# Differential attention: the next head's projections in the first four of five steps, its turning in the fifth

### Which function is being tuned?

```python
q = rms_norm(q.reshape(bsz, n, DA_HEADS, 2, DA_DQK), lp['da_qn_g'])
k = rms_norm(k.reshape(bsz, n, DA_HEADS, 2, DA_DQK), lp['da_kn_g'])
if rope is not None:
    q = apply_axial_rope(q, rope[0], rope[1])
    k = apply_axial_rope(k, rope[0], rope[1])
...
s = jnp.einsum('bhcqd,bhckd->bhcqk', qblk, k).astype(jnp.float32) * scale
p = jax.nn.softmax(s, axis=-1)
a = p[:, :, 0] - lam * p[:, :, 1]
return jnp.einsum('bhqk,bhkv->bhqv', a.astype(v.dtype), v)
...
o = rms_norm(jnp.transpose(o, (0, 2, 1, 3)), lp['da_subln_g']) * (1.0 - lam_init)
```

### What was edited?

The next head's projections move: tiles 0 and 1 are projected in the first step, tiles 2, 3 and 4 in the second to fourth. The fifth step holds the transposes of the next head's queries and keys instead, and its first scores. ScalarE now copies both the values and the queries and keys out of the bank, which is free when that is done (`v_ready`). The gain is multiplied into the cosines and sines once per layer (`turned`), so one multiplication less is made per tile and the sines take four instructions instead of two. The outputs of a head are held in two buffers, and its norms and transposes back are done within the first two steps of the next head.

```diff
@@ -882,7 +882,8 @@
         mx = sb("da_mx", [P, 2, 2])
         den = sb("da_den", [P, 2, 2])
         rec = sb("da_rec", [P, 2, 3])
-        o = sb("da_o", [P, NT, P])
+        o = sb("da_o", [P, 2, NT, P])
+        turned = sb("da_turned", [P, 2, 4, 2, DQK])
         lam = sb("da_lam", [P, 2 * DQK])
         lam2 = sb("da_lam2", [P, 6])
         power = sb("da_power", [P, NT])
@@ -899,6 +900,14 @@
                 lane(v.tensor_tensor(lam2[:, 4:5], lam2[:, 3:4], lam2[:, 2:3], ALU.subtract))
                 lane(v.tensor_tensor(lam2[:, 4:5], lam2[:, 4:5], cs("lam")[:, 0:1], ALU.subtract))
                 lane(v.tensor_tensor(lam2[:, 5:6], cs("subln"), cs("lam")[:, 1:2], ALU.mult))
+                gain = cs("qk_gain").rearrange("p (q d) -> p q d", q=2)
+                cos, sin = (g.c[n].rearrange("p (t d) -> p t d", t=4) for n in ("cos", "sin"))
+                for q in range(2):
+                    lane(v.tensor_tensor(turned[:, 0, :, q], cos, gain[:, q].unsqueeze(1).to_broadcast([P, 4, DQK]), ALU.mult), wait=False)
+                    parts = lambda a: a.rearrange("p t (x w e) -> p t x w e", x=2, w=2)
+                    for w_ in range(2):
+                        swapped = gain[:, q].rearrange("p (x w e) -> p x w e", x=2, w=2)[:, :, 1 - w_].unsqueeze(1).to_broadcast([P, 4, 2, 16])
+                        lane(v.tensor_tensor(parts(turned[:, 1, :, q])[:, :, :, w_], parts(sin)[:, :, :, w_], swapped, ALU.mult), wait=q and w_)
 
             @block.scalar
             def _(act):
@@ -955,10 +964,12 @@
                 for t in range(NT):
                     token_norms(0, t)
                 for h in range(H):
+                    if h:
+                        value_norms(h - 1)
                     if h + 1 < H:
                         for t in range(NT):
                             token_norms(h + 1, t)
-                    value_norms(h)
+                value_norms(H - 1)
 
             @block.tensor
             def _(pe):
@@ -968,7 +979,9 @@
                             arrived = pe.snap(l * (16 * H) + h * 16 + 16)
                             pe.wait_ge(g.w_da_loaded, arrived)
                         elif h:
-                            pe.wait_ge(st.ss_ready, NT * h + t)
+                            pe.wait_ge(st.v_ready, NT * h + t)
+                        if h and t == 0:
+                            pe.wait_ge(st.kT_taken, 2 * h)
                     for k in range(4 * part, 4 * part + 4):
                         m = nc.tensor.matmul(g.ps[:, bank_of(h, t), 0:3 * P], g.hT[:, k, tile(t)], w[:, k, :], start=k == 0, stop=k == KB - 1)
                     if part:
@@ -977,10 +990,11 @@
                 def turn(h):
                     for t in range(NT):
                         pe.wait_ge(st.qk_ready, NT * h + t + 1)
+                        if t == 0:
+                            pe.wait_ge(st.v_ready, NT * (h + 1))
                         if h and t == 0:
-                            pe.wait_ge(st.probT_taken, NT * h)
-                            pe.wait_ge(st.o_taken, NT * h)
-                            pe.wait_ge(st.ss_ready, NT * (h + 1))
+                            pe.wait_ge(st.probT_taken, NT * h - 1)
+                            pe.wait_ge(st.o_taken, NT * h - 1)
                         q, k = (qk[:, h % 2, t, 2 * i:2 * i + 2].rearrange("p m d -> p (m d)") for i in range(2))
                         nc.tensor.transpose(g.ps[:, 5, tile(t)] if t < 4 else g.ps[:, 6, 0:P], q, g.c["ident"])
                         m = nc.tensor.transpose(g.ps[:, 7, tile(t - 1)] if t else g.ps[:, 6, P:2 * P], k, g.c["ident"])
@@ -1005,11 +1019,9 @@
 
                 def turn_back(h):
                     pe.wait_ge(st.on_ready, h + 1)
-                    pe.wait_ge(st.probT_taken, NT * (h + 1))
-                    if h + 1 < H:
-                        pe.wait_ge(st.qT_taken, 2 * h + 4)
+                    pe.wait_ge(st.probT_taken, NT * (h + 1) + int(h + 1 < H))
                     for t in range(NT):
-                        i = nc.tensor.transpose(g.ps[:, 4 + t // 4, (t % 4) * P:(t % 4 + 1) * P], o[:, t], g.c["ident"])
+                        i = nc.tensor.transpose(g.ps[:, 4 + t // 4, (t % 4) * P:(t % 4 + 1) * P], o[:, h % 2, t], g.c["ident"])
                     i.then_inc(st.yT_ready, 1)
 
                 for t in range(NT):
@@ -1023,28 +1035,37 @@
                     if t + 1 < NT:
                         scores(T + 1)
                     if h + 1 < H:
-                        project(h + 1, t, 0)
-                    if h and t == 0:
+                        if t == 0:
+                            project(h + 1, 0, 0)
+                            project(h + 1, 0, 1)
+                        elif t + 1 < NT:
+                            project(h + 1, t + 1, 0)
+                        else:
+                            turn(h + 1)
+                    if h and t == 1:
                         turn_back(h - 1)
                     pe.wait_ge(st.comb_ready, T + 1)
                     if T:
                         pe.wait_ge(st.probT_taken, T)
-                    if h and t == 0:
+                    if h and t == 1:
                         pe.wait_ge(st.yT_taken, 2 * h)
                     for b in range(nb):
                         i = nc.tensor.transpose(g.ps[:, 4 + b // 4, (b % 4) * P:(b % 4 + 1) * P], prob[:, T % 2, 0, tile(b)], g.c["ident"])
                     i.then_inc(st.probT_ready, 1)
                     if h + 1 < H:
-                        project(h + 1, t, 1)
+                        if t == 0:
+                            project(h + 1, 1, 0)
+                            project(h + 1, 1, 1)
+                        elif t + 1 < NT:
+                            project(h + 1, t + 1, 1)
+                        else:
+                            scores(T + 1)
                     pe.wait_ge(st.probT_taken, T + 1)
                     if T:
                         pe.wait_ge(st.o_taken, T)
                     for b in range(nb):
                         i = nc.tensor.matmul(g.ps[:, 6, 0:P], probT[:, b], val[:, h % 2, 0 if t == 0 else b + 1], start=b == 0, stop=b == nb - 1)
                     i.then_inc(st.o_ready, 1)
-                    if t == NT - 1 and h + 1 < H:
-                        turn(h + 1)
-                        scores(T + 1)
                 turn_back(H - 1)
 
             @block.scalar
@@ -1056,7 +1077,9 @@
                     act.wait_ge(st.proj_ready, NT * h + t + 1)
                     if h >= 2 and t == 0:
                         act.wait_ge(st.v_stored, 16 * (h - 1))
-                    lane(s.copy(val[:, h % 2, t], g.ps[:, bank_of(h, t), 2 * P:3 * P]), st.v_ready)
+                        act.wait_ge(st.k_stored, 16 * (h - 1))
+                    lane(s.copy(val[:, h % 2, t], g.ps[:, bank_of(h, t), 2 * P:3 * P]), wait=False)
+                    lane(s.copy(qk[:, h % 2, t].rearrange("p m d -> p (m d)"), g.ps[:, bank_of(h, t), 0:2 * P]), st.v_ready)
 
                 def queries(h):
                     act.wait_ge(st.qkT_ready, h + 1)
@@ -1080,21 +1103,22 @@
                 for T in range(H * NT):
                     h, t = T // NT, T % NT
                     nk = keys(T)
+                    if h + 1 < H and t == 0:
+                        values(h + 1, 0)
+                    if h + 1 < H and t + 1 == NT:
+                        queries(h + 1)
                     act.wait_ge(st.probT_ready, T + 1)
                     if T:
                         act.wait_ge(st.o_ready, T)
                     lane(s.copy(probT[:].rearrange("p b q -> p (b q)")[:, 0:nk], g.ps[:, 4:6, :].rearrange("p b n -> p (b n)")[:, 0:nk]), st.probT_taken)
-                    if t + 1 < NT:
+                    if t + 1 < NT or h + 1 < H:
                         exponents(T + 1)
+                    if h + 1 < H and t + 1 < NT:
+                        values(h + 1, t + 1)
                     act.wait_ge(st.o_ready, T + 1)
-                    if h and t == 0:
-                        act.wait_ge(st.yT_ready, h)
-                    lane(s.activation(o[:, t], g.ps[:, 6, 0:P], ACT.Copy, scale=rec[:, T % 2, 0:1]), st.o_taken)
-                    if h + 1 < H:
-                        values(h + 1, t)
-                        if t == NT - 1:
-                            queries(h + 1)
-                            exponents(T + 1)
+                    if h >= 2 and t == 0:
+                        act.wait_ge(st.yT_ready, h - 1)
+                    lane(s.activation(o[:, h % 2, t], g.ps[:, 6, 0:P], ACT.Copy, scale=rec[:, T % 2, 0:1]), st.o_taken)
 
             @block.vector
             def _(dve):
@@ -1105,11 +1129,6 @@
                 def token_sums(h, t):
                     four = slice(4 * t, 4 * t + 4)
                     dve.wait_ge(st.v_ready, NT * h + t + 1)
-                    if h >= 2 and t == 0:
-                        dve.wait_ge(st.k_stored, 16 * (h - 1))
-                    if h:
```

(55 more changed lines are left out.)

### Where does the old version spend its time?

How to read it: one execution, slowest core, us unless ns; L and a number is a source line. 1 busy time by engine, 2 the same in 40 slices (tenths; PEclk the granted TensorE clock), 3 DMA queues, 4 the chain that set the end, 5 groups by cost and what they waited for, 6 DMA issues and landing times. The chain is left out here.

```text
span 4531.9 us, 81404 instructions
## 1 busy us (share of the span) xinstructions
PE 3915.0 (86%) x34256; PEld 2607.9 (58%) x34256; DVE 1662.6 (37%) x3896; ACT 971.0 (21%) x2266; POOL 223.7 (5%) x226
## 2 busy tenths in 40 slices
PE   5886779999879978999968777799998799699998
PEld 3674446777778843444346644467777787334443
DVE  1445535555532232111124545455555322311111
ACT  2221223333321110000022212233333211100000
POOL 0001100000000000111100011000000000011110
PEclk8998889999989978999979989799999899799999
DMA  5400000000022137999853010000000221389997
GB/s 209 175 6 34 17 31 19 19 17 3 3 100 71 68 162 272 399 393 397 313 211 139 4 34 32 18 17 19 18 3 3 105 70 63 162 309 394 394 398 301
DMA packets 86965, 612.23 MB, mean 135 GB/s; under 512 B 14132, under 2 KB 26420, under 8 KB 52292
## 3 DMA queue, kind: packets, MB, share of 16 engines
q1 hardware_dynamic: 74308, 583.88, 32.8%
q0 software_dynamic: 12288, 23.07, 2.3%
HBM read 581.19 MB, written 30.97 MB: 135 GB/s over the span
## 5 line engine op out<-in xcount | busy, mean ns | idle before, releaser
L2510 PE MATMUL ps<-expert_w,expert_xT 128*64 128x512 f32 x2048 | 459.0, 601 | 3.2 <-DVE expert_xT L2599 3.2
L2510 PEld LDWEIGHTS ps<-expert_w,expert_xT 128*64 128x64 f32 x2048 | 142.6, 138 | 289.0 <-issue 285.3
L1269 PE MATMUL ps<-merge_h_high,merge_w_high 128*128 128x320 f32 x768 | 261.1, 340 | 19.6 <-DVE merge_h_low L1333 19.6
L973 PE MATMUL ps<-w_da,hT 128*128 128x384 f32 x640 | 236.2, 520 | 40.8 <-DVE da_stat L1114 30.7
L1270 PE MATMUL ps<-merge_h_low,merge_w_high 128*128 128x320 f32 x768 | 238.9, 311 | 0.0
L1271 PE MATMUL ps<-merge_h_high,merge_w_low 128*128 128x320 f32 x768 | 238.7, 311 | 0.0
L2515 PE MATMUL ps<-expert_w,expert_xT 128*32 128x256 f32 x4096 | 234.3, 380 | 0.0
L2510 PE MATMUL ps<-expert_w,expert_hT_l 128*64 128x512 f32 x1024 | 226.8, 595 | 0.5 <-ACT expert_hT_l L2584 0.5
L1276 PE MATMUL ps<-yT,merge_w 128*128 128x320 f32 x768 | 222.1, 432 | 0.0
L1587 PE MATMUL ps<-hT,w_rw 128*128 128x320 f32 x640 | 212.2, 459 | 0.6
L2515 PEld LDWEIGHTS ps<-expert_w,expert_xT 128*32 128x32 f32 x4096 | 126.5, 110 | 129.0 <-issue 52.1
(11 more groups left out here) (424 smaller groups left out, 7108.4 us busy)
## 6 DMA issues: line engine op xcount, KB each, us to landing
expert_w<-in_w_expert SPq DMA_DIRECT2D x192, 2048.0 KB, 18.2
w_mod_ring<-in_w_mod SPq DMA_DIRECT2D x32, 1024.0 KB, 7.3
merge_w<-in_w_merge SPq DMA_DIRECT2D x48, 512.0 KB, 3.7
w_mod_first<-in_w_mod SPq DMA_DIRECT2D x8, 2048.0 KB, 14.6
w_ml<-in_w_ml SPq DMA_DIRECT2D x6, 2048.0 KB, 7.8
w_da<-in_w_da SPq DMA_DIRECT2D x8, 1536.0 KB, 6.6
w_rw<-in_w_rw SPq DMA_DIRECT2D x8, 1536.0 KB, 6.4
merge_w<-in_w_merge SPq DMA_DIRECT2D x48, 256.0 KB, 3.9
```

The lines of the kernel that those rows point to most:

```text
L973: m = nc.tensor.matmul(g.ps[:, bank_of(h, t), 0:3 * P], g.hT[:, k, tile(t)], w[:, k, :], start=k == 0, stop=k == KB - 1)
L1269: nc.tensor.matmul(bank, high[:, k], xh, start=q == 0 and k == 0, stop=False)
L2510: m = mm(g.ps[64 * n:64 * n + 64, bank, :], lhs, w[:, j, kk, 512 * n:512 * n + 512], start=first, stop=last)
```

### What were the times without the change?

| | us |
|---|---|
| time, median of three runs (lowest, highest) | 4537.6 (4534.05, 4546.19) |
| profiled execution, time | 4534.05 |
| profiled execution, span | 4531.9 |
| TensorE busy in the span | 3915.0 (86%) |
| VectorE busy in the span | 1662.6 (37%) |
| ScalarE busy in the span | 971.0 (21%) |
| 355.5 to 570 us, most of the first attention stage: TensorE / VectorE / ScalarE busy | 167.22 / 111.92 / 45.94 of 214.5 |

### What was predicted before the run?

TensorE was taken to bound the kernel, idling where it waits on VectorE. About 5 us for each of six boundaries, 30 us, less 4 us for new products, net about 25 us, gave 4512 us, range 4494 to 4530.

### Faster or slower?

Faster: a run takes 0.88% less time than it did.

The changed kernel took 4500.10 us in the median (4488.95 to 4519.27, 8 runs), the kernel before 4541.82 us (4533.58 to 4552.18, 8 runs). The ratio is 0.9912, 95% interval 0.989 to 0.9934: 41.7 us, or 0.9%, faster. The eight executions of the changed kernel lie in two groups, 4489 to 4495 us and 4505 to 4519 us, so its median is a value between them.

A forecast was written before the change was run, and what follows sets the result against it.

The forecast's parts named there:

- the step that failed: Projections' wait for the bank within the steps: ScalarE emptying it removes nearly all of 5.1 us a head.
- 4.6 us for the bank: Gain at each of six boundaries from the bank's wait: nearly all of 5.1 us goes, 0.5 us left for the second tile.
- 1.7 us for the boundary itself: Boundary again 15 to 16 us, but with the fifth step's combination and transposes within it: about 1.7 us out of the head.
- -1.3 us for the previous head's finishing: Finishing the previous head now stands ahead of the combination, so its wait of 1.4 us grows by about 1.3 us.
- Combined probabilities where no finishing stands ahead: Steps wait 4.5 us for the combined probabilities, 1.5 us a head; no gain from this in the sum.
- The boundary's length from the end of the last projection: Head boundary, from the last projection: again 15 to 16 us, with the fifth step's rotation chain staying.
- The six products per layer that fold the gain: Six new products at each layer's start cost 1.3 to 2.6 us each layer, 4 us in all.
- The other side: Fifth step's turn holds TensorE uncovered until keys are copied: 8 us more a head, six times, gives 4560 us; slower 0.06.

### Why the time was about right and its cause was not

**Outcome and main cause.** The forecast was 4512 us with a range of 4494 to 4530; the change took 4500.1 us, 41.7 us less than before. The main cause is the place of ScalarE's copy of the next head's projection in its own list: ahead of the copy of the step's output instead of behind it. With only that moved in the old kernel, its two attention stages fell by 37.6 us, of 43.2 us with the whole change. With only that undone in the changed kernel, they rose by 28.9 us. Moved ahead, the copy starts 0.3 to 0.5 us after the start of the step's product instead of 1.8 us, because it no longer stands behind ScalarE's wait for that product. VectorE's sums, the turning (scaling and rotating the next head's queries and keys) and then the combination of the two softmaxes into probabilities start with it. In the old kernel this shows in the projections' wait for the one PSUM bank that they all go through, 15.3 us in the first layer before and 3.1 us with the copy moved. In the changed kernel, where that wait is small anyway, undoing it shows in TensorE's waits for the combined probabilities, which rose from 9.9 to 18.9 us in each layer.

**Who empties the bank: the step that failed.** The forecast put nearly all of the projections' wait for their bank, 5.1 us a head, down to ScalarE emptying it instead of VectorE. Its size was right: 15.3 us for three heads before, 1.7 us after. Its cause was not. With that handover alone the wait for the bank fell to 3.3 us, but the wait for the combined probabilities rose from 4.5 to 11.8 us, and the two stages gained only 10.0 us. With the copy moved ahead and VectorE still emptying the bank, its wait fell as far, to 3.1 us, and the stages gained 37.6 us. Here a wait that was removed at one end of a chain of three engines came back in large part at the next place where TensorE meets the chain, as the chain itself did not start earlier. That the time came into the range is therefore partly luck: the forecast did not name the part of the change that brought most of it.

**The sum: a term left out and one too small.** For each of six head boundaries (from one head's last steps to the next head's first) the forecast added 4.6 us for the bank, 1.7 us for the boundary itself and -1.3 us for the previous head's finishing: 5 us. By the stage times it was 7.7 us: 43.2 us, and 1.4 us in each layer that the stage lost ahead of its first scores (39.8 to 41.2 us in the first), over six. TensorE's waits behind the first scores, over three boundaries in the first layer and the same within 0.1 us in the second, show where the difference lies:

- The bank: 15.3 to 1.7 us, 4.5 us a boundary, as forecast.
- Combined probabilities where no finishing stands ahead: 6.4 to 1.9 us, 1.5 us a boundary. The forecast named this wait, 1.5 us a head, but put its fall at nothing, without a reason. They are gone in all steps but the last head's last.
- The boundary (the next head's transposes and first scores, and the fifth step's transposes held up behind them; the first head's own scores are counted in both): 27.7 to 20.3 us, 2.4 us instead of 1.7. The turning starts 2.1 us after the start of the product ahead of it instead of 3.5 us, which the forecast had not counted, and a tile's turning took 2.06 us instead of 2.37 us with the gain folded into the tables. The boundary's length from the end of the last projection was forecast at 15 to 16 us and was 14.3 us.
- The finishing: 4.2 to 8.0 us, 1.3 us a boundary more, as forecast.

That is some 7.2 of the 7.7 us, and the 2.7 us that the forecast lacked, six times, are about the 16 us between the forecast gain of 25 to 26 us and the measured 41.7 us.

**The parts that the change is named after.** Moving the projections into the first four steps, turning within the fifth, later value norms and the folded gain added only 1.4 us in both stages beyond the two changes to ScalarE's copy (that it takes queries and keys too, and that it stands ahead of the output). They have to go together: with the projections moved and the turning left behind the fifth step's product, the stages took 26.0 us longer than with the change, since TensorE then sat idle for 4.2 us in the fifth step, while VectorE turned a tile ahead of the combination.

**Costs that were forecast.** The wait for the combination behind the previous head's finishing was to grow by 1.3 us from 1.4 us; it was 2.68 us, so that is right. The six products per layer that fold the gain were to cost 1.3 to 2.6 us; from the stage's first VectorE instruction to the first projection, 2.6 us became 4.3 us, so 1.7 us, right as well.

**The other side.** The way to a slower kernel was an uncovered wait of 8 us more a head in the fifth step. TensorE's waits there, for the turning and at last for the copies of queries and keys, were 0.6, 1.4, 1.6 and 2.1 us, 5.7 us in all. The waits between the fifth step's product and the next head's first projection had been 2.3, 1.4, 1.7, 1.5 and 1.2 us before, 8.1 us. So the waits there grew shorter and not longer.

**What stays open.** The kernel outside attention took from 3985 to 4009 us in the profiles, with no edit there. A granted clock at 1.2 GHz in five stretches of the stage behind the first attention, where another execution of the same kernel kept 2.4 GHz, goes with a difference of 18 us between the two, from the end of one attention stage to the start of the next. Why the clock fell in some executions and not in others was not tried. For that reason the 9.4 us by which the median of the old kernel with only the copy moved lies under the whole change is not taken as a gain of its attention, which was 5.6 us slower in both layers together. Nor is it shown that the whole change makes the whole kernel faster than that one move does.

ScalarE's copy of a projection that was ready stayed behind its wait of 1.1 to 1.2 us for the step's product, and came 1.5 us earlier, counted from that product, when it was placed ahead. The Trainium skill, "PSUM — Partial Sum Buffer", section "Engine vs sequencer instructions", says that the queues of ScalarE and VectorE are strictly first in, first out. The traces agree.

### What carries over to other kernels?

Before handing work from one engine to another because a buffer is freed late, look at what stands ahead of the freeing instruction in its engine's own list: a copy that is ready should not stand behind a wait for something later. Judge a removed wait by the length of the whole stage, not by its own row, since it may return as another engine's row. When work is moved out of a step, look at what it had been covering there: here the moved projections had filled the time in which VectorE turned a tile, and turning within the step had to take their place.

### What did the runs show of the hardware?

The granted clock in a stage that no edit touched differed between executions of the same kernel: 0.91 and 1.00 over 100 us with TensorE equally busy (93.2 and 93.0 us), so that the time between the attention stages came out at 1998.5 and 1980.5 us. In the slower execution the clock stood at 1.2 GHz in five stretches, 44 us together, and in the faster one at 2.4 GHz throughout that part. The same idle time of TensorE, 2.02 us, stood shortly ahead of the first of the five places in both, so that idle time alone did not decide it. The 18 us are nearly half of the gain to be explained, and were told apart from it by timing the edited stage by itself.
